# Hybrid attention layer on eight cores: gate weights scaled on ScalarE, output weights loaded in pieces, mixer B's reciprocals one job later

### What is the reference?

```python
# D_MODEL 1024, BATCH 8, SEQ 4096, HEAD_DIM 64, mixer A: 8 query heads, 2 key/value heads; mixer B: 8 heads
hdn = rmsnorm(x, norm_gain)                       # eps 1e-6, gain of 1024 values
proj = jnp.einsum("bsd,de->bse", hdn, w_in)       # w_in 1024 x 3328
q_a, k_a, v_a, g_a, q_b, k_b, v_b, g_b = split(proj)
q_a, k_a, q_b, k_b = rope(rmsnorm(each head, its gain), pos)
o_a = banded_attention(q_a, k_a, v_a, 127, sinks=sinks_a)        # causal window of 128 tokens
o_b = dilated_attention(q_b, k_b, v_b)     # (window, dilation) = (128,1), (512,4), (2048,16),
                                           # merged by their softmax denominators
mixed = concat([o_a * silu(g_a), o_b * silu(g_b)], axis=-1)
x = x + jnp.einsum("bse,ed->bsd", mixed, w_out)   # w_out 1024 x 1024
```

### What does the change do?

Three places are edited. In block 0, the eight weight halves of the gates (numbers 18 to 25) are scaled by ScalarE, counted by a semaphore of their own; VectorE, not ScalarE, copies the first two turned x tiles; x tiles 2 and 3 and two constants are issued from ScalarE's queue; the first two weight halves no longer wait for x tile 1; x tiles 4 to 7 and the second pair of rotary tables are loaded later. In attention, the output weights, which were loaded in one transfer at its start, are loaded in eight pieces, one ahead of the gate multiplication of each of the groups 8 to 15 that end a token tile. And ScalarE's reciprocal and VectorE's division of mixer B's groups move one job later in their programs.

```diff
@@ -34,7 +34,8 @@
 GATE = [C_GA + 128 * i for i in range(4)] + [C_GB + 128 * i for i in range(4)]
 
 WCOLS = [512, 0, 1792, 256, 1280, 2048, 1536, 2304, 2560, 768, 1024, 2816, 3072]
-NHW = 2 * len(WCOLS)
+
+NHV = 2 * WCOLS.index(C_GA)
 
 
 def wblock(col):
@@ -182,7 +183,7 @@
     d_o16, d_kp, d_g16, d_vst = sems("d_o16", NSO), sems("d_kp", NKP), sems("d_g16", NSG), sems("d_vst", 2)
     d_vast, d_xsT = sem("d_vast"), sems("d_xsT", 2)
 
-    s_w = sem("s_w")
+    s_w, s_wa = sem("s_w"), sem("s_wa")
 
     s_ss, s_ln, s_rs, s_xs16 = sem("s_ss"), sem("s_lnss"), sem("s_rstd"), sem("s_xs16")
     s_pj, s_ms, s_rot = sem("s_pj"), sem("s_ms"), sem("s_rot")
@@ -230,6 +231,18 @@
         else:
             e.wait_ge(d_xsT[n % 2], 64 * ((n + 1) // 2))
 
+    def load_x_tile(e, k):
+        xv = T["x"].rearrange("(n j a r) d -> n r a j d", j=NJJ, a=NA, r=NR)
+        for a in range(NA):
+            e.dma_start(out=xt[k % NXT][32 * a:32 * a + 32, :], in_=xv[k // 4][k % 4][a]).then_inc(d_xt[k % NXT], 16)
+
+    def wait_scaled(e, h):
+
+        if h < NHV:
+            e.wait_ge(s_w, h + 1)
+        else:
+            e.wait_ge(s_wa, h - NHV + 1)
+
     def stored(e, n):
 
         for s in range(NSO):
@@ -247,7 +260,7 @@
             wait_pj_free(e, g)
             wait_xsT(e, n)
             if n == 0:
-                e.wait_ge(s_w, 2 * wblock(col) + 2)
+                wait_scaled(e, 2 * wblock(col) + 1)
             for dc in range(8):
                 i = e.matmul(pj(g)[:], lhsT=w16[:, dc, col:col + 128], rhs=xsT[n % 2][:, dc, :],
                              start=(dc == 0), stop=(dc == 7))
...
@@ -356,12 +369,25 @@
             e.wait_ge(s_tr, j + 1)
             e.activation(out=xsT[0][:, :, j * 128:(j + 1) * 128], in_=tr_ps[j][:], func=AF.Copy).then_inc(s_x0, 1)
 
+        def scale_weights(h):
+
+            c0 = WCOLS[h // 2]
+            e.wait_ge(d_ws[h % NWS], 16 * (h // NWS + 1))
+            for x in range(4):
+                dc = 4 * (h % 2) + x
+                i = e.activation(out=w16[:, dc, c0:c0 + 256], in_=wst[h % NWS][:, x, :], func=AF.Identity,
+                                 scale=gain_sb[:, dc:dc + 1])
+            i.then_inc(s_wa, 1)
+
+        e.dma_start(out=ident_sb[:], in_=T["ident"]).then_inc(d_const, 16)
+        e.dma_start(out=gain_sb[:], in_=T["gain_pc"]).then_inc(d_const, 16)
+        for k in (2, 3):
+            load_x_tile(e, k)
         for j in range(4):
             squares(j)
             rms(j, j + 1)
-            if j >= 1:
-                keep_turned(j - 1)
-        keep_turned(3)
+        for j in (2, 3):
+            keep_turned(j)
         for g, (n, kind, i) in enumerate(GROUPS):
             if kind == "qk":
                 if i == (12 if n == 0 else 0) and n + 1 < NTB:
@@ -371,6 +397,10 @@
                 square_and_copy(n, g, i)
                 if n == 0 and 8 <= i < 12:
                     squares(i - 4)
+                if n == 0 and i >= 9:
+                    scale_weights(NHV + i - 9)
+            elif kind == "vb" and n == 0:
+                scale_weights(NHV + 4 + i)
             elif kind == "gate":
                 if i == 0:
                     inverse_norm(n, NQK - 2)
@@ -446,21 +476,26 @@
                 e.wait_ge(d_vast, 16 * n)
             e.tensor_copy(out=vast[:], in_=va_ps[:]).then_inc(s_va, 1)
 
-        for j in range(4):
-            scale_x(j)
+        def keep_turned(j):
+            e.wait_ge(s_tr, j + 1)
+            e.tensor_copy(out=xsT[0][:, :, j * 128:(j + 1) * 128], in_=tr_ps[j][:]).then_inc(s_x0, 1)
+
+        scale_x(0)
+        scale_x(1)
+        keep_turned(0)
+        scale_x(2)
+        keep_turned(1)
+        scale_x(3)
         for h in range(4):
             scale_weights(h)
 
-        weights_at = {0: (4, 5), 1: (6, 7), 3: (8, 9), 5: (10, 11), 6: (12, 13), 8: (14, 15), 9: (16, 17), 10: (18, 19),
-                      11: (20, 21), 12: (22, 23)}
+        weights_at = {0: (4, 5), 1: (6, 7), 3: (8, 9), 5: (10, 11), 6: (12, 13), 8: (14, 15), 9: (16, 17)}
         for g, (n, kind, i) in enumerate(GROUPS):
             after_chunk = g and GROUPS[g - 1][1] == "qk"
             if kind == "vb":
                 copy_vb(n, g, i)
                 if n == 0:
                     scale_x(4 + i)
-                    if i < 2:
-                        scale_weights(24 + i)
             if after_chunk:
                 rotate_sin(n, GROUPS[g - 1][2])
             if kind == "qk":
@@ -484,7 +519,7 @@
         def load_weights(h):
             c0 = WCOLS[h // 2]
             if h >= NWS:
-                e.wait_ge(s_w, h - NWS + 1)
+                wait_scaled(e, h - NWS)
             e.dma_start(out=wst[h % NWS][:], in_=w_view[:, 4 * (h % 2):4 * (h % 2) + 4, c0:c0 + 256]).then_inc(d_ws[h % NWS], 16)
 
         def add(k):
@@ -503,12 +538,14 @@
             e.tensor_copy(out=kp16[x % NKP][:].rearrange("p (j a r) -> p r a j", a=NA, r=NR),
                           in_=o16[k % NSO][:].rearrange("p (r a j) -> p r a j", a=NA, r=NR)).then_inc(s_kp, 1)
 
-
-        e.wait_ge(d_xt[1], 64)
         for h in range(10):
+            if h == 2:
+
+                e.wait_ge(d_xt[1], 64)
             load_weights(h)
 
-        weights_at = {0: (10, 11), 2: (12, 13), 4: (14, 15), 5: (16, 17), 7: (18, 19), 8: (20, 21), 9: (22, 23), 10: (24, 25)}
+        weights_at = {0: (10, 11), 2: (12, 13), 4: (14, 15), 5: (16, 17), 7: (18, 19), 8: (20, 21), 9: (22,), 10: (23,),
+                      11: (24,), 12: (25,)}
         for k in range(NTB * NQK):
             add(k)
             for h in weights_at.get(k, ()):
@@ -520,15 +557,13 @@
                     to_token_order(x)
 
     def sync(e, load_first_pair):
-        xv = T["x"].rearrange("(n j a r) d -> n r a j d", j=NJJ, a=NA, r=NR)
         vbv = T["VBs"].rearrange("(n j a r) m e -> n r a j m e", j=NJJ, a=NA, r=NR)
         vav = T["VAs"].rearrange("(n j a r) e -> n a j r e", j=NJJ, a=NA, r=NR)
 
         def load_x(k):
             if k >= NXT:
                 e.wait_ge(s_xs16, k - NXT + 1)
-            for a in range(NA):
-                e.dma_start(out=xt[k % NXT][32 * a:32 * a + 32, :], in_=xv[k // 4][k % 4][a]).then_inc(d_xt[k % NXT], 16)
+            load_x_tile(e, k)
 
         def load_tables(n):
             if n >= 2:
@@ -563,18 +598,20 @@
                 e.wait_ge(s_pj, (n - 1) * NG)
             e.dma_start_transpose(out=xsT[n % 2][:, :, j * 128:(j + 1) * 128], in_=xs16[k % 4][:]).then_inc(d_xsT[n % 2], 16)
 
-        for k in range(4):
+        for k in range(2):
             load_x(k)
-        for dst, src in ((gain_sb, "gain_pc"), (gv, "gvec"), (bones_sb, "bones"), (rmat_sb, "rmat"), (ident_sb, "ident")):
+        for dst, src in ((gv, "gvec"), (bones_sb, "bones"), (rmat_sb, "rmat")):
             e.dma_start(out=dst[:], in_=T[src]).then_inc(d_const, 16)
         load_tables(0)
         for n, kind, i in GROUPS:
             if kind == "qk":
-                if i == 0 and n + 1 < NTB:
+                if i == (6 if n == 0 else 0) and n + 1 < NTB:
                     load_tables(n + 1)
                 if i >= 5:
                     store_qk(n, i - 5)
                 if n == 0 and 3 <= i < 7:
+
+                    e.wait_ge(s_pj, i + 1)
                     load_x(4 + i - 3)
                 if 0 < n < NTB - 1 and i in (3, 5, 7, 9):
                     turn_x(4 * (n + 1) + (i - 3) // 2)
@@ -862,10 +899,10 @@
             e.wait_ge(s_ln, f + 1)
             e.activation(out=Rt[f % 2][:], in_=Rt[f % 2][:], func=AF.Exp, scale=-1.0).then_inc(s_rec, 1)
 
-        for k in range(NJ + LAG + 2):
+        for k in range(NJ + LAG + 3):
             if k < NJ:
                 exponentials(k)
-            g = ended(k, 1)
+            g = ended(k, 2)
             if g is not None and GROUPS_OUT[g].kind == "tok" and GROUPS_OUT[g].c >= 4:
                 reciprocal(g)
             g = ended(k, 0)
@@ -913,10 +950,10 @@
             num = ol_ps[g % 2][:, 0, :] if G.c < 4 else tot[f % 2][:, 0, :]
             e.tensor_tensor(out=M1[f % 2][:], in0=num, in1=Rt[f % 2][:], op=ALU.mult).then_inc(s_m1, 1)
 
-        for k in range(NJ + LAG + 3):
+        for k in range(NJ + LAG + 4):
             if k < NJ:
                 mask(k)
-            g = ended(k, 2)
+            g = ended(k, 3)
             if g is not None and GROUPS_OUT[g].kind == "tok" and GROUPS_OUT[g].c >= 4:
                 divide(g)
             g = ended(k, 1)
@@ -930,14 +967,17 @@
 
     def gpsimd(e):
         e.memset(ones_sb[:], 1.0).then_inc(s_ones, 1)
-
-        P["stored"](e, NTB)
-        e.wait_ge(P["s_pj"], NG * NTB)
-        e.dma_start(out=wo16[:], in_=T["w_out"].rearrange("(c p) e -> p c e", p=128)).then_inc(d_wo, 16)
+        wo_view = T["w_out"].rearrange("(c p) e -> p c e", p=128)
         for G in GROUPS_OUT:
             if G.kind == "res":
                 continue
             f, b, nq = G.fin, G.fin % 2, G.n - 4 * G.w
+            if f == 8:
+
+                P["stored"](e, NTB)
```

(7 more changed lines are left out.)

### What does the profiler show before the change?

The page is one execution under the profiler, slowest core; times in us unless marked ns, Lnnn a source line. Parts: engine busy times, 40 slices in busy tenths (PEclk is TensorE's granted clock), DMA queues, the critical chain, the costliest instruction groups (busy, mean ns, idle before and its releaser), DMA issues.

```text
span 1068.5 us, 23645 instructions; the slowest of 8 cores (1045.6 to 1068.5 us)
## 1 busy us (share of the span) xinstructions
PE 829.0 (78%) x7456; PEld 446.6 (42%) x7456; DVE 696.2 (65%) x884; ACT 636.7 (60%) x952; POOL 359.3 (34%) x272
## 2 busy tenths in 40 slices
PE   1657789898998989899854567766677777898897
PEld 1213334343433334344433455554455555643343
DVE  1799384867859394958544677776667777853233
ACT  4562567667576677657674776667996767720000
POOL 1455154463726254545514432222441021110000
PEclk9988899999999999999976787778988878889999
DMA  8876855462636364253498863543877539049898
GB/s 201 231 192 175 180 119 148 90 167 66 162 86 143 106 128 124 60 145 77 112 178 196 197 160 93 134 106 82 175 183 186 148 111 213 4 121 306 276 301 256
DMA packets 178696, 163.94 MB, mean 153 GB/s; under 512 B 121232, under 2 KB 151952, under 8 KB 178064
## 3 DMA queue, kind: packets, MB, share of 16 engines
q1 hardware_dynamic: 156896, 117.33, 47.3%
q0 software_dynamic: 6320, 19.93, 6.9%
q10 hardware_dynamic: 15360, 25.18, 6.7%
HBM read 108.90 MB, written 48.23 MB: 147 GB/s over the span
## 4 chain that ended last, share of the span: by engine, by line
PE 36%; ACT 19%; issue 16%; DVE 14%; DMA 10%; SPq 2%; ACTq 2%; POOL 1%; DVEq 1%; POOLq 0%
PE pj_ps L252 16%; ACT Pb L848 9%; PE st_ps L1065 5%; DMA MTs<-Mx 5%; PE ol_ps L1065 5%; PE ol_ps L783 3%; DVE tot L904 3%; DMA wst<-w_in 3%; ACT junk L308 2%; PE st_ps L722 2%; ACT qc L329 2%; DVE tb L426 2%; ACT sq L325 2%; DVE w L395 2%; DMA mt<-MTs 2%
## 5 line engine op out<-in xcount | busy, mean ns | idle before, releaser
L252 PE MATMUL pj_ps<-xsT,w 128*128 128x512 bf16 x1344 | 313.6, 388 | 14.2 <-DVE w L395 5.3
L848 ACT ACTIVATE Pb<-st_ps 128x1024 bf16<-128x1024 f32 (+1 forms) x236 | 227.1, 1011 | 57.1 <-PE st_ps L722 56.1
L783 PE MATMUL ol_ps<-Pb,V 128*64 128x128 bf16 (+1 forms) x1616 | 170.0, 270 | 70.1 <-DVE M L914 47.6
L496 POOL TENSOR_TENSOR tc<-ta,tb 128x512 f32<-128x512 f32 x104 | 134.1, 1290 | 209.9 <-DVE tb L426 209.8
L252 PEld LDWEIGHTS pj_ps<-xsT,w 128*128 128x128 bf16 x1344 | 130.2, 99 | 176.2 <-issue 32.3
L884 DVE TENSOR_TENSOR Pb<-Pb,mask_b 128x1024 bf16<-128x1024 bf16 (+1 forms) x172 | 136.1, 806 | 62.2 <-ACT Pb L848 61.7
L783 PE MATMUL ol_ps<-Pb,ones_sb 128*64 128x128 bf16 (+1 forms) x1616 | 167.4, 266 | 3.5 <-issue 3.5
L722 PE MATMUL st_ps<-Qc,Kc 64*128 64x128 bf16 (+1 forms) x1616 | 115.0, 265 | 59.8 <-ACT Pb L848 58.6
L418 DVE SCALAR_TENSOR_TENSOR ta<-pj_ps,gv,cosb 128x512 f32<-128x512 f32 x104 | 76.9, 740 | 121.8 <-ACT qc L329 121.8
L783 PEld LDWEIGHTS ol_ps<-Pb,V 128*64 128x64 bf16 x1616 | 104.7, 129 | 112.3 <-issue 106.3
L433 DVE TENSOR_TENSOR o<-tc,rinv 128x512 bf16<-128x512 f32 x104 | 147.6, 1431 | 0.0
(11 more groups left out here) (51 smaller groups left out, 905.6 us busy)
## 6 DMA issues: line engine op xcount, KB each, us to landing
xt<-x SPq DMA_DIRECT2D x128, 128.0 KB, 3.7
x<-x SPq DMA_DIRECT2D x128, 128.0 KB, 6.4
out<-acc ACTq DMA_DIRECT2D x128, 128.0 KB, 5.8
wst<-w_in POOLq DMA_DIRECT2D x26, 512.0 KB, 5.9
QTs<-o SPq DMA_DIRECT2D x64, 128.0 KB, 3.7
GTs<-g ACTq DMA_DIRECT2D x64, 128.0 KB, 3.4
Qc<-QTs SPq DMA_DIRECT2D x16, 512.0 KB, 9.1
Gc<-GTs SPq DMA_DIRECT2D x16, 512.0 KB, 6.8
```

The costliest lines, as they stand in the source:

```text
L252: i = e.matmul(pj(g)[:], lhsT=w16[:, dc, col:col + 128], rhs=xsT[n % 2][:, dc, :], start=(dc == 0), stop=(dc == 7))
L496: e.tensor_tensor(out=tc[cs][:], in0=ta[cs][:], in1=tb[cs][:], op=ALU.add).then_inc(s_tc, 1)
L783: i = e.matmul(at(ol[p, t, :]), lhsT=ones_sb[:] if t else v[h], rhs=pb[:, h, col:col + width], start=begin, stop=J.last and col + width == ...
L848: e.activation(out=Pb[k % NP][:, :, J.col0:], in_=st_ps[k % 2][:, :, J.col0:], func=AF.Exp).then_inc(s_exp, 1)
```

### What were the times without the change?

| what | value |
|---|---|
| time, median of 3 runs | 1065.67 us (1063.89 to 1071.2) |
| profiled execution, its time | 1070.03 us |
| profiled execution, span of the slowest core (core 1) | 1068.5 us |
| spans of the eight cores | 1045.6 to 1068.5 us |
| busy in the span | PE 829.0 (78%), PEld 446.6 (42%), DVE 696.2 (65%), ACT 636.7 (60%), POOL 359.3 (34%) |
| 0 to 30 us | PE busy 7.46, DVE 6.46, ACT 11.90, DMA share 0.90 |
| 60 to 100 us | PE busy 25.59, DVE 40.00, ACT 17.08, DMA share 0.72 |
| 555 to 565 us | PE busy 0.00, DVE 0.00, ACT 1.22, DMA share 1.06 |
| 600 to 800 us | PE busy 136.82, DVE 145.80, ACT 151.38, DMA share 0.59 |

### Did it help?

The edit saved 4.5% of the run time.

The changed kernel takes 1019.14 us (median of 4 runs, 1014.66 to 1023.54); the kernel before took 1068.43 us in the same comparison. The ratio is 0.9552, with a 95% interval of 0.9484 to 0.962: about 48 us, or 4.5%, faster. (In some executions a part of the chip ran at a lower clock, one of the four of the kernel before among them: the medians of this document count such executions, the ratios leave them out.) The profiled execution has a span of 1018.7 us on its slowest core (core 2), beside 1068.5 us before.

The account below looks back on a forecast made before the run. The prediction took three places to be bounded by waits rather than one engine's work: the start, the start of attention and mixer B. It summed 1065.7 - 10 - 10 - 12 = about 1034 us, 8 times in 10 between 1016 and 1053 us.

Parts of the forecast that it names:

- 10 us at the start: First 115 us: fewer competing first loads and eight weight halves off VectorE make the kernel 10 us shorter.
- 10 us from the output weights: Start of attention: loading the output weights in pieces saves 15 us and gives back some 5 us, 10 us net.
- 12 us in mixer B: Mixer B: a quarter of ScalarE's 47 us idle before logarithms of tot is gained; much of it becomes waiting for scores.
- the step: First 115 us: taking eight of 26 weight halves off VectorE, with shorter transfers, saves 10 us, ScalarE being part idle.
- 15 us less for the first store: Start of attention: without the output-weight load ahead, the first store of Mx takes about 8 us instead of 23.45 us.
- 5 us given back: Attention: the weight pieces stand ahead of eight later stores in a crowded DMA stretch and cost some 5 us.
- 6 us from eight halves taken off VectorE: First 115 us: eight of 26 weight halves leave VectorE's 19 us of scaling, about 6 us less.
- 5 us from shorter transfers: First 115 us: holding back 2.5 MB that compete with the first weights shortens transfers by 5 us.

### Why was the prediction right in direction and time, and where its terms were off?

The forecast was 1034 us (1016 to 1053), faster by three terms: 10 us at the start, 10 us from the output weights, 12 us in mixer B. The kernel took 1019.1 us. Two terms were too large and one was less than a third of what was measured. That the sum held was in part luck: the errors pull in opposite directions.

- **The main cause: mixer B's reciprocal and division one job later bring 44 us.** With these two moves alone put back the kernel took 1063.1 us instead of 1019.1 us. The prediction saw the wait (1.5 us before each logarithm of tot, 47 us for 32 groups) but took a quarter of it, 12 us, arguing that ScalarE would next wait for TensorE's scores, for which it already waited 52.2 us from 560 to 900 us. This is the term that was mis-sized. From the kernel with both moves put back to the changed kernel, the wait for tot fell from 47.3 to 13.2 us (median of the eight cores), and in mixer B the wait for scores did not grow but fell as well, from 36.3 to 28.8 us; together 41.6 us, where mixer B's two halves became 41.5 us shorter. The program makes the scores of a job wait for the exponential two jobs before it, so a stall of ScalarE can delay the scores too; that the 7.5 us came this way is argued, not shown. The 52.2 us were also misread as mixer B's: in the kernel before, 22.4 us of them stand ahead of 604 us, where mixer A waited for its stores.
- **A part of the 44 us was not foreseen at all.** VectorE's later division is worth about 15 us of it: with the division late but the reciprocal early, the kernel took 1047.8 us against 1063.1 us with both early. When the division came right ahead of two masks, GpSimd's multiplication that follows it ran beside them, and the pair took 2.25 us, where two masks alone take 1.28 us; one job later the sum into tot stands behind the first mask, and takes 1.22 us beside GpSimd as elsewhere. The masks' mean fell from 806 to 701 ns, over 172 masks 136.1 - 117.2 = 18.9 us of VectorE's time. With shorter masks VectorE reached tot sooner: the late division alone took ScalarE's wait for it from 47.3 to 34.6 us. The Trainium skill (SBUF — State Buffer, section "SBUF: two separate sides") says that VectorE and GpSimd hold a shared port pair one at a time, and counts a VectorE operation with two SBUF inputs among those that need it against a GpSimd operation that reads SBUF. The trace agrees: the mask that had begun kept its 0.69 us, the next (1.64 us) ended 0.55 us after GpSimd's 1.42 us were over, and the sum into tot, one of whose inputs lies in PSUM, was not held.
- **The output weights: right mechanism, half the size.** Forecast were 15 us less for the first store and 5 us given back. The store fell from 23.45 to 9.07 us, 14.4 us less. But later stores of Mx, 8.0 and 8.4 us at the time of the pieces, stayed in the chain; how much of them the pieces cost is open, as the kernel before has stores of 7.95 and 10.22 us there after its load had landed. Against the kernel with one load, mixer A's first half gained 7.6 us, the mixer B behind it lost up to 2.9 us, and the medians of time differ by 4.5 us, with intervals that overlap. The Trainium skill (DMA: Bandwidth & Descriptors, section "Two DMAs through the same engine are not ordered") states that descriptors of one queue on one DMA engine start in order. The trace fits that: the load, issued at 539.9 us, landed after 27.3 us, at 567.2 us, and the 128 KB store issued behind it on the same queue landed at 567.8 us, after 23.45 us; without the load it took 9.07 us.
- **The start: the step failed.** Forecast were 6 us from eight halves taken off VectorE and 5 us from shorter transfers. VectorE's busy time from 60 to 100 us did fall, 40.00 to 31.74 us, and of the two waits for weights of 12.80 and 10.97 us one of 6.93 us was left; but on the slowest core 12.43 us of waiting for x tile 1, which now shares the DMA engines with the first weights, stand ahead of it. And the step took VectorE's relief for time of the kernel, on the ground that ScalarE was part idle there. ScalarE works in the order of its program, and its last halves, which landed late (a wait of 9.42 us ending at 105.6 us), stood ahead of the gates: the first gate came 6 to 7 us later (at 108.0 us; 101.6 us with the whole start put back). x tile 0 landed at 9.30 us instead of 6.17 us (core 0), beside the first weights, so that the first product came at 24.7 us, as before (25.4 us). With the whole start put back the kernel took 1013.2 us instead of 1019.1 us: the change of the start brought nothing, and may cost some microseconds.

Two things stay open. The granted clock of TensorE from 600 to 800 us rose from 0.81 to 0.89 of 2.4 GHz, and its products of values (560 to 900 us) became shorter, 253 instead of 269 ns on average. With the two moves of mixer B put back the clock was 0.82 again, so it came with them; how much of the 44 us came through it was not separated. And whether the start costs 3 us, as the stages say, or 6 us, as the medians say, was not settled.

### What carries over to other kernels?

When an engine stalls on a result in the middle of a loop whose other engines wait for it in turn, do not take it for granted that the waits for other engines will fill the gap: here they shrank a little, and the whole of the stall that went was gained. Ask first whether those other waits stand in the same stretch at all. Look also at what stands beside GpSimd's operations when a VectorE instruction is moved; its place among the others was worth about a third of mixer B's gain here. Work taken from a full engine onto one that has idle time is a gain only if nothing behind it in that engine's program is needed sooner than the data that the new work waits for.

### What was not expected of the hardware?

The cost of a mask of VectorE and a multiplication of GpSimd side by side falls on whichever of the two starts second. In the changed kernel, over all eight cores, GpSimd's multiplication into mixw takes 1.16 us (median of 31) where no mask is under way when it starts, and 1.41 us (median of 225) where one is. With only the division put back it starts sooner after the mask, at 820.50 us beside a mask that runs from 820.45 to 821.14 us on core 0, and takes 1.66 us; its average is 1475 ns there and 1382 ns in the changed kernel. The mask that then starts at 821.36 us, while GpSimd still works, takes 1.35 us instead of 0.69 us.

The late reciprocal and the late division add, 29.1 + 15.4 = 44.5 us against 44.0 us together, but that this is so close is chance: the times of mixer B's two halves have 32.7 + 13.6 = 46.3 us against 41.5 us.
